# Issuing the last query weights and the second keys when the first expert is found

### What does this kernel compute?

```python
def peer_ffn(x, w_q, sub_keys, expert_u, expert_v):
    ...
    q = (xt @ w_q).reshape(n_tok, PEER_HEADS, 2, D_SUBKEY)         # 8 heads, 2 x 128
    sc = jnp.einsum('thzd,hznd->thzn', q, sub_keys)                # 128 keys each
    top_v, top_i = lax.top_k(sc, PEER_TOPK)                        # 16
    ...
    best_s, pos = lax.top_k(cand_s, PEER_TOPK)
    e_idx = jnp.take_along_axis(cand_i, pos, axis=-1)              # 16 of 16384 experts
    gate = jax.nn.softmax(best_s, axis=-1)
    ...
        hidden = jnp.einsum('pd,pkd->pk', xb, expert_u[idx])
        act = jax.nn.gelu(hidden, approximate=False)
        return jnp.einsum('pk,pkd->pd', g * act, expert_v[idx])
x = layer_norm(ALPHA * x + mix(x)); x = layer_norm(ALPHA * x + peer_ffn(x))
```

### What was edited?

SyncE now waits for `late_out_done` and for the first expert before it issues the load of weights part 3 (`q_place`, 2 MB) and the second keys (`v_b`, 0.5 MB). Its separate wait for `PVB` is gone, since `late_out_done` comes behind it in TensorE's order. Nothing else is changed.

```diff
@@ -423,12 +423,10 @@
 
             evacuated(sp, ("sgu",))
             evacuated(sp, ("pool",))
+            sp.wait_ge(late_out_done, 1)
+            sp.wait_ge(expert_ready, 1)
             load_wq(3)
-
-            produced(sp, ("PVB",))
             load(keys_sb[1], keys[1], keys_loaded[1])
-
-            sp.wait_ge(late_out_done, 1)
             load(spread_ln2, rows_ln2_in, rows_ln2_loaded)
 
             sp.wait_ge(out_ready, 1)
```

### Where does the old version spend its time?

One profiled execution on the slowest core, in us unless ns is written; L12 is line 12 of the kernel. 1 busy time (PEld: TensorE's weight loads), 2 busy tenths in 40 slices (PEclk: granted clock), 3 DMA queues, 4 the chain that ended last, 5 costly groups with the idle time before them and its releaser, 6 DMA issues.

```text
span 293.4 us, 4853 instructions; the slowest of 8 cores (290.2 to 293.4 us)
## 1 busy us (share of the span) xinstructions
PE 173.4 (59%) x1957; PEld 110.3 (38%) x1957; DVE 173.3 (59%) x486; ACT 59.2 (20%) x160; POOL 90.5 (31%) x92
## 2 busy tenths in 40 slices
PE   7799999999712594746243826534212533244863
PEld 7686548685401253324121414222101321122651
DVE  3770101843495746987656886666598855644553
ACT  2341202740230321331000221040012100000002
POOL 3000300400165324125545206533321864617000
PEclk9999999999955586855755685755555555555575
DMA  6999999999989999999999999999999999999980
GB/s 156 326 343 323 324 374 299 325 331 343 304 235 290 341 342 340 345 345 342 338 351 333 344 328 280 350 329 341 332 333 345 336 334 345 329 342 328 326 290 20
DMA packets 12893, 93.04 MB, mean 317 GB/s; under 512 B 1604, under 2 KB 1860, under 8 KB 3784
## 3 DMA queue, kind: packets, MB, share of 16 engines
q0 software_dynamic: 9520, 67.11, 68.0%
q1 hardware_dynamic: 3128, 25.55, 26.8%
q10 hardware_dynamic: 224, 0.08, 0.1%
HBM read 92.47 MB, written 0.26 MB: 316 GB/s over the span
## 4 chain that ended last, share of the span: by engine, by line
DMA 45%; PE 27%; DVE 12%; issue 7%; ACT 3%; POOL 3%; SPq 1%; POOLq 0%; DVEq 0%; ACTq 0%
DMA w_place<-in_experts,expert 42%; PE psum L489 6%; PE psum L482 6%; PE psum L743 4%; POOL w_place L1373 3%; DMA w_place<-in_w_in 3%; DVE o_place L1248 3%; PE psum L683 3%; PE psum L624 2%; PE psum L534 2%; DVE diag L1258 1%; ACT active L911 1%; PE psum L511 1%; ACT o_place L825 1%; ACT x_place L836 1%
## 5 line engine op out<-in xcount | busy, mean ns | idle before, releaser
L743 PE MATMUL psum<-w_place,diag 128*32 128x128 f32 x1024 | 65.8, 406 | 105.7 <-DVE diag L1258 105.5
L1373 POOL DMA_INDIRECT w_place<-in_experts,expert x67 | 81.6, 1217 | 134.5 <-PE psum L743 100.0
L743 PEld LDWEIGHTS psum<-w_place,diag 128*32 128x32 f32 x1024 | 36.8, 154 | 133.1 <-DVE diag L1258 130.2
L1248 DVE SCALAR_TENSOR_TENSOR o_place<-w_place,o_place 128x1024 f32<-128x1024 f32 x32 | 39.2, 1225 | 25.0 <-DMA w_place<-in_experts,expert 24.9
L1248 DVE SCALAR_TENSOR_TENSOR o_place<-w_place,x 128x1024 f32<-128x1024 f32 x32 | 39.1, 1222 | 15.4 <-DMA w_place<-in_experts,expert 15.3
L911 ACT ACTIVATE active<-hidden 128x1 f32<-128x1 f32 x64 | 13.0, 202 | 139.6 <-DVE o_place L1248 139.5
L1258 DVE TENSOR_SCALAR diag<-same_token,active,gate 128x32 f32<-128x32 f32 x64 | 25.7, 402 | 20.9 <-ACT active L911 20.9
L482 PE MATMUL psum<-w_place,x_place 128*128 128x256 f32 (+1 forms) x80 | 20.4, 406 | 2.0 <-DMA w_place<-in_w_in 1.7
L489 PE MATMUL psum<-x_place,w_place 128*128 128x128 f32 (+2 forms) x80 | 18.0, 382 | 0.0
L482 PEld LDWEIGHTS psum<-w_place,x_place 128*128 128x128 f32 x80 | 14.7, 190 | 6.6 <-DMA w_place<-in_w_in 2.3
L489 PEld LDWEIGHTS psum<-x_place,w_place 128*128 128x128 f32 x80 | 11.4, 191 | 5.9 <-issue 3.9
(11 more groups left out here) (196 smaller groups left out, 194.2 us busy)
## 6 DMA issues: line engine op xcount, KB each, us to landing
q_place<-in_wq SPq DMA_DIRECT2D x4, 2048.0 KB, 20.2
o_place<-in_w_out SPq DMA_DIRECT2D x1, 4096.0 KB, 44.7
w_place<-in_w_in SPq DMA_DIRECT2D x1, 3072.0 KB, 22.6
w_place<-in_w_in SPq DMA_DIRECT2D x2, 1536.0 KB, 30.7
q_place<-in_x_rolled SPq DMA_DIRECT2D x3, 512.0 KB, 10.2
w_place<-in_experts,expert POOLq DMA_INDIRECT x67, 20.7
w_place<-in_w_in SPq DMA_DIRECT2D x2, 512.0 KB, 8.2
w_place<-in_w_in SPq DMA_DIRECT2D x1, 1024.0 KB, 13.2
```

Of the source, the lines that this page charges most:

```text
L743: last = nc.tensor.matmul(y_of[2 * s // STEPS][rows(r), i, :], diag[:, s % DIAGS, :], ring[:, s % RING, at:at + HALF_WIDE], start=False, s ...
L1248: nc.vector.scalar_tensor_tensor(out=products[:, s % 2, :], in0=ring[:, s % RING, 0:D], scalar=1.0, in1=x1_of[2 * s // STEPS], op0=ALU.mul ...
L1373: return nc.gpsimd.indirect_dma_start(out=out, out_offset=None, in_=experts, element_offset=first, in_offset=bass.IndirectOffsetOnAxis(ap= ...
```

### How long did it take before?

| | before |
|---|---|
| time, median of 3 | 296.99 us (295.69 to 297.59) |
| profiled execution: its time, its span | 295.13 us, 293.4 us |
| spans of the 8 cores | 290.2 to 293.4 us |
| mean granted TensorE clock, per core | 0.687 to 0.695 |
| busy PE / DVE / ACT / POOL | 59% / 59% / 20% / 31% of the span |
| moved by DMA | 93.04 MB, mean 317 GB/s |
| share of 16 DMA engines: gathers' queue / SyncE's queue | 68.0% / 26.8% |
| chain that ended last | DMA 45%, PE 27%, DVE 12%, issue 7% |

### Faster or slower?

New time over old: 1.0182, so slower.

The changed kernel takes 302.46 us (median of 4 runs, 301.28 to 302.85) against 297.1 us (median of 4 runs of the kernel before). The ratio is 1.0182 with a 95% interval of 1.0136 to 1.0228, so the change costs 5.4 us. In some executions of any of these kernels the cores of one die run some per cent longer at a lower granted clock (310.28 us in one of ten of the first experiment, where the others took 298.55 to 301.14); all times, medians and ratios here are of the other executions. The profiled execution took 302.85 us. Its cores spanned 297.9 to 301.1 us (mean 299.3); those of before spanned 290.2 to 293.4 us (mean 291.9). This pair of traces is thus 7.4 us apart on the mean core and 7.7 us in time: the profiled execution of before (295.13 us) was quicker than all its four timed runs, and that of after was the longest of its four.

A forecast was written before the change was run, and what follows sets the result against it. From the first gather on, bytes moved by the DMA engines bound the kernel, so earlier idle time is paid at the end. The terms +7.8 - 1.8 - 1.3 = +4.7 us gave 301.7 us, between 299.0 and 304.5 us.

The forecast's parts named there:

- an empty stretch ahead of it is paid at the end: Before the first gather: idle DMA engines, from about 74 to about 81.5 us, cost time at the end.
- the gross loss: Second keys and weights part 3, 2.62 MB held until 79.5 us, run beside the gathers: +7.8 us at about 335 GB/s.
- 3.1 us as returned: From 80 us, a second full queue lifts three thin stretches to 335 GB/s: 1.8 us in the first, 1.3 in two others.
- the sum: Whole kernel: +7.8 - 1.8 - 1.3 = +4.7 us.
- no computation starts sooner: At the first expert: TensorE and VectorE set its time, not a load, so holding loads back gains nothing there.
- weights part 3 still lands in time: After the hold: weights part 3 lands before 100 us, ahead of its use by queries(1) near 117 us.
- The use it named near 117 us: queries(1), which use weights part 3; the load was to land before 100 us, ahead of them.
- Its way to the other side: Early gathers: ring slack hides the gap, 297 or 295 us; chance within 1% 0.13, faster by over 1% 0.05.

The follow-up runs named there:

- the first experiment: The kernel before, with weights part 3 and the second keys held back only until TensorE transposed the second half of x1: 299.71 us, ratio 1.0009.

### Why was the prediction right, and which of its terms was not?

The main cause is the empty stretch of the DMA engines. In the changed kernel they stand idle from about 73 us to between 80 and 82 us, depending on the core, while TensorE and VectorE work towards the first expert, and from the first gathers on they are full nearly to the end (share 1.00 at 335 GB/s between 160 and 240 us), so bytes that were not moved in that stretch are moved at the end. What shows it: with the two loads (2.62 MB) left out altogether the kernel took the time of the kernel before (ratio 1.0000, 0.9978 to 1.0022), although the same stretch was empty; and with both loads kept but issued at about 72 us, so that their bytes moved ahead of the gathers', it took that time too (ratio 1.0009). The loads cost nothing ahead of the gathers and 5.4 us beside them.

The bytes of all 8 cores between 60 and 100 us (mean rate times 40 us) give the size, at 335 GB/s. The last four rows are from a later set of runs, in which no trace of the kernel before was taken, so the kernel with the two loads held only until about 72 us, whose time was that of before (1.0009), stands for it.

| kernel | mean GB/s, 60 to 100 us | bytes missing | at 335 GB/s | measured |
|---|---|---|---|---|
| before | 310.5 | | | |
| the change | 251.5 | 2.36 MB | 7.0 us | +5.4 us (+4.0 to +6.8) |
| loads held only until about 72 us | 307.8 | | | +0.3 us |
| loads held until the second gather had landed | 245.8 | 2.48 MB | 7.4 us | +6.8 us |
| weights part 2 held too (4.72 MB), until the first expert | 203.9 | 4.16 MB | 12.4 us | +12.4 us |
| loads left out | 243.5 | 2.57 MB, never loaded | 0 us | 0.0 us |

The measured losses are worked out from the ratios; the medians themselves are 7.3 and 12.8 us apart for the two longer holds. In a third set of runs the hold was cut short, so that the loads went out some 3 us ahead of the first gather: 1.06 MB more were moved by 100 us than by the change in that set, which is 3.2 us, and the kernel was 3.1 us faster than the change.

Point by point:

- The prediction said that what bounds the kernel from the first gather on is the DMA engines, so that an empty stretch ahead of it is paid at the end. That held: the loss grew from +6.8 us (2.62 MB held until the second gather had landed) to +12.4 us (4.72 MB held until the first expert was known).
- It took 7.8 us for the gross loss, all the held bytes. The traces show a little less: from 72 to 82 us the mean of the cores fell from 287.6 to 54.1 GB/s, 2.33 MB or 7.0 us. In the kernel before they did not run at the full rate up to 82 us either (195 GB/s from 80 to 82 us, mean of the cores), so a part of those 10 us was thin there too.
- It took 3.1 us as returned, since the stretch from 80 to 84 us had moved only 183 GB/s and the two behind it 293 and 266, which a second full queue was to lift to 335. This is the step that failed. 183 GB/s was the slowest core's value; the mean of the 8 cores was 252 GB/s before and 267 after, and from 84 to 92 us 286 before and 288 after. That is 15 GB/s for 4 us and 2 for 8 us, 0.08 MB, 0.2 us. From 80 to 82 us the held loads only took the place of the tail of the same loads (188 GB/s after, 195 before). From 82 to 84 us they did lift the rate, from 309 to 346 GB/s. Behind that the gathers' queue alone fills the engines: in the two stretches from 84 to 92 us their share was 1.04 and 0.98 already before the change, and with no loads at all the slowest core still moved 309 GB/s from 84 to 88 us. Where the engines are full a second queue adds work, not bandwidth. The Trainium skill says the same ("Trainium Kernel Development and Optimization", Key Constraints): DMAs issued from different engines' queues run on the same 16 DMA engines and interleave. The rates from 84 to 92 us agree with that. Why they were 286 GB/s there at a full share, and 334 from 160 to 240 us, no run shows.
- The two errors point opposite ways and are of unlike size: 0.8 us too much loss and 2.9 us too much return. With the traces' values the sum would have been about +7 us. That is what the profiled pair shows (7.4 us between the mean cores), and what two runs of the change in the third set come close to (6.3 us by the medians), as does the hold until the second gather had landed (6.8 us). The 5.4 us of the timed runs has an interval of 4.0 to 6.8 us, so the near hit at 302.46 us for 301.7 us owes something to luck.
- It said that no computation starts sooner, and that weights part 3 still lands in time. Both held: the first gather started at 80.02 us after 79.53 us, and part 3 landed at 92.1 us. The use it named near 117 us was misread, since the queries that need part 3 ran at 102.3 us before (and at 109.7 us after); 92.1 us is ahead of that too. Only with the loads held until the second gather had landed did it come late, and TensorE waited 1.1 to 1.7 us for it on three of the 8 cores.
- Its way to the other side was that a ring of 8 slots has slack that absorbs late bytes. The time shows none of it here: a hole of 2.4 MB ahead of 67 MB of gathers at a full queue came out whole at the end.
- The first dot product moved from 88.2 to 93.7 us, 5.5 us, a number that begs to be taken for the cause of a loss of 5.4 us. It is not. With the loads put behind the first two gathers it started at 88.8 us on average, and the kernel still lost 6.8 us. The delay is another sign of the same bytes. From 82 to 92 us the slowest core moved 2.93 MB, of which 2.18 MB were of SyncE's queue: the loads had a start of some 4 us, as the first gather's first packet moved only at 85.8 us (82.6 us before the change). From 88 to 90 us both queues moved side by side:

```profile
q1 hardware_dynamic: 27, 0.44, 64.9%
q0 software_dynamic: 24, 0.20, 31.8%
```

These are packets and MB of SyncE's queue (q1) and of the gathers' (q0): nearly as many packets of each, of 16 KB and of 8 KB, so two bytes of the loads for one of the gathers. The Trainium skill ("DMA: Bandwidth & Descriptors", Queues, rings and completion order) has each DMA engine go round between the queues that have work, packet by packet. The nearly equal counts agree with that; the 4 us start of the loads is another matter, and what caused it no run shows.

### What carries over to other kernels?

Where a kernel ends in a long stretch bound by memory traffic, look for the places ahead of it where the DMA engines run dry; a load that stands there can be free, and to move it into the bound stretch costs its bytes at the full rate, here 2.62 MB for 5 to 7 us. To see whether a load is free, leave it out: if the time stays, it costs nothing where it stands, and should not be moved into the bound stretch. A first step that starts later is no proof of a loss, and one that starts earlier is no gain, when the stream behind it is what sets the end. And take what a thin stretch can give back from all cores, not from the slowest alone.

### What did the runs show of the hardware that was not expected?

- A gather took longer to start moving bytes than a plain load. In the kernel without the two loads, the first gather's first packet moved 1.9 to 3.2 us after GpSimd began the instruction, over the 8 cores (the slowest core began at 81.01 us and moved 0 GB/s from 82 to 84 us). In the changed kernel, whose DMA engines stood idle, the first packet of weights part 3 moved 0.9 to 2.3 us after its issue. So the kernel before, too, has a thin place between its last plain load and its first gather (93 and 107 GB/s in the two microseconds from 81 to 83 us of its slowest core).
- The stream that came second waited longer still. In the changed kernel the first gather, begun 0.2 us after the issue of weights part 3, moved its first packet 4.5 to 5.7 us after its start. With the loads held until the second gather had landed it was the other way round: weights part 3 moved its first packet 4.4 to 4.8 us after its issue. No run shows what it waited for.
- The last set of runs was on a chip that granted TensorE less clock ahead of the first expert. From 68 to 76 us the four cores of one die had 0.81 and those of the other 1.00; from 30 to 56 us they had 0.86 and 0.93 to 0.94 in the trace of the change, while TensorE was busy throughout both stretches. In the traces of the two other sets all 8 cores had 1.00 from 68 to 76 us. The first gather came at 82.9 to 87.8 us on that chip, later on the die with the lower clock, after 79.0 to 81.1 us in the other sets, and the kernel before took 302.68 us there. That the clock alone makes that chip slower was not tried.
